# A new order at the first chunks and in the merges, and attention scores of two heads in the two row halves

### What does this kernel compute?

```python
h = RMSNorm(x)
u, q, k, v, g_pool, g_attn = split(h @ W_in)          # 512 columns each for u, q, k, v; 1024 for each gate
q, k = RMSNorm_head(q), RMSNorm_head(k)               # 8 heads of 64
z = einsum('bhqd,bhkd->bhqk', q, k) * 64 ** -0.5      # stick-breaking attention, strictly causal
mix = sigmoid(g_pool) * (pool(u) @ W_pool_up) + sigmoid(g_attn) * (attn(z, v) @ W_attn_up)
x = x + mix @ W_out
x = x + MoE(RMSNorm(x))                               # top 4 of 32 experts, clamped SwiGLU
```

### Which lines change?

- The first chunk of the transposed x goes to a bank of its own, each of the first two chunks has its own signal, and for these two chunks ScalarE and VectorE split x ahead of the weights. The two sums of squares of x come after chunks 5 and 7, and the mean after the last chunk.
- PE runs dummy matmuls of 128 by 128 (six at the start, three after the transposes of x, five after the router, three ahead of the gather).
- In the merges VectorE takes the remainder of merge j - 1 after the sum of merge j.
- The keys are kept as two heads to 128 partitions, without zeros (the fill on GpSimd and half of the four copies on VectorE go). The score matmuls of a pair of heads use partitions 0 to 63 and 64 to 127 and alternate; the masks come after both.

```diff
@@ -123,7 +123,7 @@
         out_sb = gate_ring[:, 4:8, FH:2 * FH]
         act_f = act_in[:].rearrange("p a k n -> p a (k n)").bitcast(F32)
         hT = carve(scratch, 0, KD, S)
-        kz = carve(scratch, 4096, HEADS, S)
+        kT = carve(scratch, 4096, PAIRS, S)
         x1 = carve(scratch, 4096, T, D)
         squares = carve(scratch, 6144, 2, BLK)
         soft = carve(scratch, 6144, 2, 384)
@@ -216,7 +216,6 @@
         s_rows, s_cols = sem("rows_transposed"), sem("cols_ready")
         s_proj, s_first = sem("projected"), sem("first_half_projected")
         s_qkn, s_vn, s_tr, s_qk = sem("qk_normed"), sem("v_ready"), sem("qk_transposed"), sem("qk_ready")
-        s_kz0 = sem("kz_zeroed")
         s_dT = sem("pool_diff_ready")
         s_z, s_ln, s_sp = sem("scores_done"), sem("ln_done"), sem("softplus_done")
         s_acc, s_prob, s_o = sem("logprob_done"), sem("prob_done"), sem("attn_done")
@@ -298,6 +297,9 @@
         PROJ = (6, 2, 4)
         TR = (0, 6)
 
+        def xT_of(k):
+            return bank[5][:, 0:S] if k == 0 else bank[k // 2][:, (k % 2) * S:(k % 2 + 1) * S]
+
         def head_bank(h):
             return 2 * (h // 2 % 3) + h % 2
 
@@ -493,8 +495,6 @@
             pool.wait_ge(s_mean, 1)
             power(tiny[:, 4:6], tiny[:, 2:4], T).then_inc(s_rstd, 1)
             pool.wait_ge(s_rstd, 1)
-            nc.gpsimd.memset(kz, 0.0).then_inc(s_kz0, 1)
-            pool.wait_ge(s_kz0, 1)
             for n in range(2):
                 pool.wait_ge(s_mean, 2 + n)
                 power(tiny[:, 16 + 16 * n:32 + 16 * n], tiny[:, 16 + 16 * n:32 + 16 * n], 2 * HEADS) \
@@ -553,18 +553,21 @@
 
 
             for n in range(1 + KD // 2):
-                split(0, slice(n, n + 1))
-                for k in ((0,), (1,), (2, 3), (4, 5), (6, 7))[n]:
+                if n >= 2:
+                    split(0, slice(n, n + 1))
+                for k in range(KD)[FIRST_CHUNKS[n]]:
                     if k == 0:
                         act.wait_ge(s_cols, 1)
-                    if k % 2 == 0:
-                        act.wait_ge(s_xT, k // 2 + 1)
-                    nc.scalar.activation(act_in[:, 0, k, :], bank[k // 2][:, (k % 2) * S:(k % 2 + 1) * S], ACT.Copy,
+                    if k < 2 or k % 2 == 0:
+                        act.wait_ge(s_xT, k + 1 if k < 2 else k // 2 + 2)
+                    nc.scalar.activation(act_in[:, 0, k, :], xT_of(k), ACT.Copy,
                                          scale=cols[:, ROW_G1 + k:ROW_G1 + k + 1]).then_inc(s_hTh, 1)
-                if 1 <= n <= T:
-                    t = n - 1
+                if n < 2:
+                    split(0, slice(n, n + 1))
+                if n >= 3:
+                    t = n - 3
                     act.wait_ge(s_x[t], 16)
-                    nc.scalar.activation(kz.rearrange("p a b -> p (a b)")[:, t * D:(t + 1) * D], x_sb[:, t],
+                    nc.scalar.activation(carve(scratch, 4096, T, D)[:, t], x_sb[:, t],
                                          ACT.Square, accum_out=tiny[:, t:t + 1]).then_inc(s_sumsq, 1)
             split(1)
             for n in range(2):
@@ -755,17 +758,18 @@
                        ALU.subtract).then_inc(s_lo, 1)
 
             for n in range(1 + KD // 2):
-                split(0, slice(n, n + 1))
-                for k in ((0,), (1,), (2, 3), (4, 5), (6, 7))[n]:
-                    dve.wait_ge(s_hTh, k // 2 * 2 + 2)
-                    nc.vector.scalar_tensor_tensor(out=act_in[:, 1, k, :],
-                                                   in0=bank[k // 2][:, (k % 2) * S:(k % 2 + 1) * S],
+                if n >= 2:
+                    split(0, slice(n, n + 1))
+                for k in range(KD)[FIRST_CHUNKS[n]]:
+                    dve.wait_ge(s_hTh, k + 1 if k < 2 else k // 2 * 2 + 2)
+                    nc.vector.scalar_tensor_tensor(out=act_in[:, 1, k, :], in0=xT_of(k),
                                                    scalar=cols[:, ROW_G1 + k:ROW_G1 + k + 1],
                                                    in1=act_f[:, 0, k * S:(k + 1) * S], op0=ALU.mult,
                                                    op1=ALU.subtract).then_inc(s_hT, 1)
-                if n == 1 + T:
-                    dve.wait_ge(s_sumsq, T)
-                    mean(0, (tiny[:, 2:4], tiny[:, 0:2]), D)
+                if n < 2:
+                    split(0, slice(n, n + 1))
+            dve.wait_ge(s_sumsq, T)
+            mean(0, (tiny[:, 2:4], tiny[:, 0:2]), D)
             split(1, ONE)
             dve.wait_ge(s_mean, 1)
             link(nc.vector.tensor_scalar(tiny[:, 8:10], tiny[:, 2:4], EPS, None, ALU.mult))
@@ -807,14 +811,9 @@
                     .then_inc(s_qk, 1)
             split(3, ONE)
             dve.wait_ge(s_tr, 2)
-            dve.wait_ge(s_kz0, 1)
-            kz_v = kz.rearrange("p (a h) n -> p a h n", h=2)
             for b in range(2):
-                for half in range(2):
-                    r = slice(half * HD, (half + 1) * HD)
-                    nc.vector.tensor_scalar(kz_v[r, 2 * b:2 * b + 2, half, :],
-                                            bank[TR[1] + b][r, :].rearrange("p (a n) -> p a n", n=S),
-                                            cols[r, ROW_K:ROW_K + 1], None, ALU.mult).then_inc(s_qk, 1)
+                nc.vector.tensor_scalar(kT[:, 2 * b:2 * b + 2, :], bank[TR[1] + b][:].rearrange("p (a n) -> p a n", n=S),
+                                        cols[:, ROW_K:ROW_K + 1], None, ALU.mult).then_inc(s_qk, 1)
             split(3, TWO)
             for v in (uT, sumA, sumB):
                 link(nc.vector.memset(v[:, :, 0:PAD], 0.0))
@@ -823,6 +822,12 @@
             def bias_rest(count, stage, part):
                 dve.wait_ge(s_cast, count)
                 tt(stage, stage, part, ALU.subtract).then_inc(s_left, 1)
+
+            def merged_rest(j):
+                dve.wait_ge(s_mhi, j + 1)
+                dve.wait_ge(s_mf, j + 1)
+                tt(act_in[:, 1, 2 * j:2 * j + 2, :], gate_p[:, 2 * j:2 * j + 2, :],
+                   carve(act_f[:, 0, :], 2 * j * S, 2, S), ALU.subtract).then_inc(s_mrg, 1)
 
             for n, (name, j) in enumerate(UNITS):
                 t = STEP.get(n, -1)
@@ -896,10 +901,10 @@
                     tt(v, both, v, ALU.mult).then_inc(s_ev, 1)
                     dve.wait_ge(s_ev, n + 1)
                     tt(m, m, v, ALU.add).then_inc(s_mf, 1)
-                    dve.wait_ge(s_mhi, j + 1)
-                    dve.wait_ge(s_mf, j + 1)
-                    tt(act_in[:, 1, 2 * j:2 * j + 2, :], m, carve(act_f[:, 0, :], 2 * j * S, 2, S), ALU.subtract) \
-                        .then_inc(s_mrg, 1)
+                    if j:
+                        merged_rest(j - 1)
+                    if j == 3:
+                        merged_rest(3)
                 if n in LO_OF:
                     split(*LO_OF[n])
             split(10, TWO)
@@ -1142,17 +1147,23 @@
                 return nc.tensor.matmul(o, lhsT, rhs, start=start, stop=True, skip_group_check=True)
 
 
+            def run_idle(to, count):
+
+                for _ in range(count):
+                    mm(to[:, 0:P], ident[:], ident[:], True)
+
             pe.wait_ge(s_const, 1)
+            run_idle(bank[7], 6)
             for t in range(T):
                 pe.wait_ge(s_x[t], 16)
                 for k in range(KD):
-                    last = nc.tensor.transpose(bank[k // 2][:, (k % 2) * S + t * P:(k % 2) * S + (t + 1) * P],
-                                               x_sb[:, t, k * P:(k + 1) * P], ident[:])
-                    if t == T - 1 and k % 2:
+                    last = nc.tensor.transpose(xT_of(k)[:, t * P:(t + 1) * P], x_sb[:, t, k * P:(k + 1) * P], ident[:])
+                    if t == T - 1 and (k == 0 or k % 2):
                         last.then_inc(s_xT, 1)
                 if t == 0:
                     pe.wait_ge(s_g1, 16)
                     nc.tensor.transpose(bank[4][:, 0:KD], rows[0:KD], ident[0:KD, 0:KD]).then_inc(s_rows, 1)
+            run_idle(bank[7], 3)
 
             def mm3(o, stat, mov, start):
 
@@ -1235,7 +1246,7 @@
             project(2, bank[PROJ[2]:PROJ[2] + T], no_wait, s_proj, lambda: transposed(kn, TR[1], 2 * T))
 
             pe.wait_ge(s_const, 7)
-            pe.wait_ge(s_qk, 6)
+            pe.wait_ge(s_qk, 4)
             pe.wait_ge(s_vn, T)
             for n, (name, j) in enumerate(UNITS):
                 t = STEP.get(n, -1)
@@ -1259,10 +1270,12 @@
                 if 0 <= t < PAIRS:
                     if t >= 3:
                         pe.wait_ge(s_oT, 2 * (t - 3) + 2)
-                    for h in (2 * t, 2 * t + 1):
-                        o = bank[head_bank(h)]
-                        mm(o[:, 0:S], kz[:, h, 0:P], qT[:, h // 2, :], True)
-                        mm(o[:, S:S + P], kz[:, h, P:S], qT[:, h // 2, P:S], False)
+                    heads = [(bank[head_bank(2 * t + half)], slice(half * HD, (half + 1) * HD)) for half in range(2)]
+                    for o, r in heads:
```

(6 more changed lines are left out.)

### What does the profiler show before the change?

The page is one execution under the profiler, slowest core; times in us unless marked ns, Lnnn a source line. Parts: engine busy times, 40 slices in busy tenths (PEclk is TensorE's granted clock), DMA queues, the critical chain, the costliest instruction groups (busy, mean ns, idle before and its releaser), DMA issues.

```text
span 1099.4 us, 14027 instructions
## 1 busy us (share of the span) xinstructions
PE 1011.1 (92%) x5712; PEld 484.3 (44%) x5712; DVE 266.9 (24%) x476; ACT 181.9 (17%) x253; POOL 18.1 (2%) x37
## 2 busy tenths in 40 slices
PE   7999998999999998999989898888888988898897
PEld 7989997333333333333333333333333333333332
DVE  6656685211111111111111111111111001111111
ACT  6377455110000000000000000000000000000001
POOL 3100001000000000000000000000000000000000
PEclk9999998999999999999999999999999999999999
DMA  9934669999999999999999999999999999999997
GB/s 329 329 124 130 230 242 383 429 423 424 426 427 428 426 427 423 424 426 426 427 427 429 426 425 427 426 426 426 426 426 425 425 427 427 426 429 427 424 426 284
DMA packets 62072, 431.09 MB, mean 392 GB/s; under 512 B 6412, under 2 KB 25376, under 8 KB 29248
## 3 DMA queue, kind: packets, MB, share of 16 engines
q1 hardware_dynamic: 62000, 430.74, 95.0%
q10 hardware_dynamic: 48, 0.01, 0.0%
HBM read 429.69 MB, written 1.05 MB: 392 GB/s over the span
## 4 chain that ended last, share of the span: by engine, by line
PE 55%; DMA 36%; DVE 4%; SPq 3%; issue 2%; ACT 1%; DVEq 0%
PE bank L1142 53%; DMA gate_ring<-in_w_gate_up_dram 31%; DMA down_ring<-in_w_down_dram 4%; SPq L356 2%; DVE area_x L1070 1%; PE bank L1484 1%; DVE area_m L732 1%; DMA raw<-in_w_in_dram 1%; DVE w_lo L732 0%; SPq L420 0%; DVE area_x L1054 0%; DVE area_x L732 0%; SPq L430 0%; DVE area_x L1055 0%; PE bank L1473 0%
## 5 line engine op out<-in xcount | busy, mean ns | idle before, releaser
L1142 PE MATMUL bank<-gate_ring,area_m 128*64 128x512 f32 x2048 | 460.5, 598 | 43.9 <-DMA gate_ring<-in_w_gate_up_dram 43.9
L1142 PEld LDWEIGHTS bank<-gate_ring,area_m 128*64 128x64 f32 x2048 | 146.0, 137 | 335.6 <-issue 260.7
L1142 PE MATMUL bank<-down_ring,area_x 128*64 128x512 f32 x1008 | 225.3, 596 | 17.2 <-DVE area_x L1070 12.2
L1054 DVE TENSOR_SCALAR area_x<-bank 128x512 f32<-128x512 f32 x28 | 19.4, 692 | 640.8 <-PE bank L1142 640.8
L1142 PEld LDWEIGHTS bank<-down_ring,area_x 128*64 128x64 f32 x1008 | 69.9, 137 | 153.7 <-issue 130.2
L1142 PE MATMUL bank<-area_m 128*128 128x128 bf16 (+5 forms) x976 | 116.4, 282 | 1.8 <-DVE area_m L732 1.1
L1142 PEld LDWEIGHTS bank<-area_m 128*128 128x128 bf16 (+4 forms) x976 | 73.7, 115 | 54.3 <-issue 49.9
L672 ACT ACTIVATE area_x<-area_x 128x512 f32<-128x512 f32 x28 | 17.6, 630 | 435.6 <-DVE area_x L1054 435.6
L680 ACT ACTIVATE area_m<-bank 64x512 f32<-64x512 f32 x56 | 33.1, 591 | 265.1 <-PE bank L1142 264.8
L1142 PE MATMUL bank<-w_hi,act_in 128*128 128x256 f32 x320 | 60.8, 289 | 2.2 <-DVE act_in L761 1.2
L1142 PE MATMUL bank<-act_in,w_hi 128*128 128x256 f32 x320 | 58.3, 284 | 0.0
(11 more groups left out here) (197 smaller groups left out, 480.8 us busy)
## 6 DMA issues: line engine op xcount, KB each, us to landing
gate_ring<-in_w_gate_up_dram SPq DMA_DIRECT2D x128, 2048.0 KB, 27.2
down_ring<-in_w_down_dram SPq DMA_DIRECT2D x126, 1024.0 KB, 21.3
raw<-in_w_in_dram SPq DMA_DIRECT2D x14, 1024.0 KB, 11.9
raw<-in_w_out_dram SPq DMA_DIRECT2D x4, 1024.0 KB, 5.9
raw<-in_w_pool_up_dram SPq DMA_DIRECT2D x2, 1024.0 KB, 11.6
raw<-in_w_attn_up_dram SPq DMA_DIRECT2D x2, 1024.0 KB, 5.1
early_down<-in_w_down_dram SPq DMA_DIRECT2D x2, 1024.0 KB, 9.8
raw<-in_w_in_dram SPq DMA_DIRECT2D x3, 512.0 KB, 7.5
```

Source lines behind the costliest of these rows:

```text
L1054: nc.vector.tensor_scalar(glu, glu_b[:], LIMIT, None, ALU.min).then_inc(s_glu, 1)
L1142: return nc.tensor.matmul(o, lhsT, rhs, start=start, stop=True, skip_group_check=True)
```

### How long did it take before?

| | before |
|---|---|
| time, median of 3 runs (lowest to highest) | 1100.51 us (1099.92 to 1101.21) |
| the profiled execution's own time | 1101.37 us |
| its span | 1099.4 us |
| PE busy | 1011.1 us (92%) |
| VectorE busy | 266.9 us (24%) |
| ScalarE busy | 181.9 us (17%) |
| DMA GB/s, slices 1 to 8 of 40 (27.5 us each) | 329 329 124 130 230 242 383 429 |
| DMA GB/s, slices 9 to 39 | 423 to 429 |

### What was expected?

PE was taken to bound the kernel up to about 180 us, then expert-weight transfers at some 425 GB/s; 1.9, 2.6 and 1.0 us sum to 5.5 us, less a little for new waits: 1095.4 us, range 1092.6 to 1098.8 us.

### Faster or slower?

The kernel needs nearly the same time, 0.25% less.

The kernel went from 1100.88 us (median of 14 runs, 1099.30 to 1102.78) to 1098.17 us (14 runs, 1096.42 to 1099.22): a ratio of 0.9975, 95% interval 0.9968 to 0.9982. That is 2.7 us faster, half of what was forecast, and the forecast was off by as much as the kernel gained. The 14 runs of the changed kernel form two groups of seven, 1096.4 to 1097.6 us and 1098.7 to 1099.2 us, with none between; their median falls into the gap, and what parts the groups is not shown.

A forecast was written before the change was run, and what follows sets the result against it.

The forecast's parts named there:

- One to one: Projections on PE, up to about 180 us: a microsecond saved there shifts the expert-weight stream and the end by as much.
- First chunks: Kernel start and first projection: start about 0.6 us earlier and most slow matmuls gone, 1.9 us together.
- later squares: Sums of squares of x: diagonal should still land about when PE needs it; at worst they delay the first projection 2 us.
- Scores: Attention scores: if the two row halves run at once, half of 0.65 us a head goes, 2.6 us for eight heads.
- Merges: Output projection: both PE waits of 0.5 us go, as VectorE no longer idles for ScalarE between merges; 1.0 us.
- Dummies at the router: Router and gather stage, where transfers are already full: the eight dummy matmuls count as zero.

### Why the prediction came out as it did

The prediction had 1095.4 us: savings of 5.5 us (1.9 us at the first chunks, 2.6 us in the scores, 1.0 us in the merges), handed on one to one by the stream of expert weights, less a little for new waits. Measured were 1098.17 us, 2.7 us faster than 1100.88 us. The range, 1092.6 to 1098.8 us, held it because it left room for half of the terms to miss; that the merges brought more than forecast was luck, and made up for part of the rest.

**The main cause of the gain** is 3.26 us that PE saves between the start of the second projection and the router: 1.8 us in the scores and 1.5 us in the merges. With the start of the kernel put back, and the scores, the merges and the dummies at the router kept, the kernel took 1097.65 us (5 runs), 3.4 us less than before (ratio 0.9964, interval 0.9950 to 0.9978). From the kernel before to the changed kernel the median span fell by 3.35 us (1099.0 us in 27 runs, 1095.65 us in 14), against 4.9 us between the two traces.

**One to one: right.** A delay of 5.28 us put on PE ahead of the attention raised the median by 4.75 us, from 2.7 us below the kernel before to 2.0 us above it (1103.11 us); the mean span rose by 5.6 us. In eight traces, of both kernels and of six variants, the router started between 167.2 and 173.4 us, and from there to the end it was always 926.8 to 927.6 us. The dense weights free the buffers of the expert weights, and from slice 8 on the changed kernel's transfers run at 422 to 429 GB/s in every full slice.

**First chunks, 1.9 us: this step failed, and it is the largest miss.** The reasoning was that dummy matmuls take away the slow matmuls, that the new order starts PE 0.6 us sooner, and that the diagonal, with which the first projection ends and which the later squares of x feed, still lands about when PE needs it. The first part is shown: three matmuls take 0.36 us from the first on, where they took 0.64 us until about 13 us. The rest did not hold from one execution to the next. The first matmul started at 9.20 us in the trace of the changed kernel, against 9.70 us before, but at 9.46, 10.05 and 10.08 us in three others with the same start.

What failed is the path: with a faster PE the first projection waits for ScalarE and VectorE. In the trace of before the chain of waits runs through PE's 98 matmuls, and PE reaches the diagonal at 22.74 us, when VectorE has long had it (20.94 us). In the changed kernel the chain runs through ScalarE (table load, splits, the later squares, the next weights) to VectorE, which has the diagonal at 21.03 us; PE is there ahead of it and starts on it at 21.09 us, 0.43 us after its last matmul, where 0.12 us is usual. No faster start of PE would have brought more in that trace than the 1.65 us between 22.74 and 21.09 us. In all five traces of kernels with the new order and its dummies PE waits there, with gaps of 0.42 to 0.62 us, and the diagonal is later than before, by 0.1 to 1.5 us.

One part of that chain is ScalarE's table load of 1.28 us, which used to run at 3.43 us under the wait for data. It now follows ScalarE's first waits, at 6.04 us in the profiled execution, and stands between the transposes and the first chunk. The Trainium skill, page "ScalarE: Activation LUTs", section "What ACT_TABLE_LOAD costs", puts such a load at about 1283 ns; the trace agrees. With the load moved to 3.43 us again, PE still started at 9.17 us, because the weights of chunk 0 were ready only then, and then waited for the diagonal; the median of 1097.02 us, from six runs, can't be told from that of the changed kernel.

Four traces of kernels with the whole new start show leads of 0.2 to 1.6 us over the start of before; in the timed runs none is left on average, and taking the new start away did not make the kernel slower (1097.65 against 1098.17 us). Why the average shows nothing of those leads stays open. That the later squares might hold up the first projection was named as a risk; of the table load the prediction said nothing.

**Scores, 2.6 us: right in mechanism, too large.** With the old scores put back alone, the time from the second projection to the router grew by 1.79 us in the trace; the median rose by only 0.6 to 0.8 us, beside a start that differs by up to 1.4 us between traces. Two heads overlap, but their scores went from 1.36 us a pair (0.65 and 0.71) to 0.86 us, not to 0.68, and three of the four pairs begin 0.09 us later behind the same matmuls. The Trainium skill, page "TensorEngine Tiling (Array Packing)", section "Tiling Modes", says that changing the tiling mode drains TensorE; the missing 0.18 us a pair and the 0.09 us ahead of it would agree with that, but no run here took the change of mode apart from the rest.

**Merges, 1.0 us: right in mechanism, too small.** With the old merges put back alone, the same time grew by 1.48 us, and the median rose by 0.9 to 1.1 us. The prediction added the two recorded waits of 0.5 us, which are gaps between modelled busy times. The starts of the matmuls around them show 1.29 us lost, and the starts right behind them another 0.2 us.

**Dummies at the router, zero: right as far as the traces show;** no run took them out alone. PE's wait there is shorter, 1.0 instead of 2.9 us, but only because the dummies fill it: VectorE's selection ends when it did, counted from the router. The granted clock does not rise either. Two stretches of the changed kernel there:

```profile
175.00:180.00 5.00, 4.04 (x26) 3.73 (x26) 4.79 (x15) 4.24 (x8) 2.89 (x4) 0.51 1.00 424
180.00:185.00 5.00, 5.00 (x53) 3.88 (x52) 2.78 (x10) 0.48 (x1) 0.00 (x0) 0.81 0.99 418
```

After the length of the stretch the columns are PE, weight loads, VectorE, ScalarE and GpSimd busy, then granted clock, DMA share and GB/s. The same work in the kernel before, five microseconds later, had 0.52 and 0.80 of full clock: about half, the lower of the two levels, in the first of these stretches, with dummies and without.

### What carries over to other kernels?

When one stage frees buffers for a stream that runs at a fixed rate, count the time of that stage's engine up to the last release: here a microsecond there moved the end by one, some 927 us later. Read a saving from the starts of the matmuls on either side of a wait rather than from the wait's own length. Before speeding up one engine at the start of a kernel, follow the others up to the point where they meet: here PE got faster and then waited for a diagonal from ScalarE and VectorE. Look also for what runs hidden under the first wait: here the table load moved with ScalarE's first instruction, onto the path. And don't take one trace's lead at the start for the average: it was 1.56 us in one and 0.18 us in another.

### What was not expected of the hardware?

With the same instructions on PE, its pace at the start differs from one execution to the next. The first eight transposes of x, behind the same six dummies, took 1.12 us in one trace, 1.51 and 1.59 in two others and 1.91 and 1.95 in two more; without dummies it was 1.94 in all three traces. The granted clock reads 1.00 there at either pace, so the column alone does not show it; the starts do. The Trainium skill, page "TensorE: Matmul & The Clock Gate", section "What's actually happening", calls the number of slow matmuls at a kernel's start run-variable. The traces agree with that, but the granted clock of 1.00 shows nothing of it.

The time of a run outside its span was 2.0 to 2.1 us in all 27 runs of before. In the changed kernel it was 2.2 us in the median but 2.7 to 3.7 us in three of 14, and on average 0.4 us more than before. It was likewise long in some runs with the merges put back (up to 3.9 us), and not in the 11 runs with the delay (2.1 us in each). Against those 27 runs the mean span fell by 3.2 us and the mean time by 2.9 us. What lies outside the span no trace here shows.
